# Mixer weight units worked by halves of the contraction, with attention outputs emptied by ScalarE

## What was changed

- A projection step computes all columns over one half of the contraction (k-tiles 0 to 3, then 4 to 7), waits for that half of the weights only, and both column halves gather in one bank over two steps.
- A semaphore `half_done` counts halves in place of `unit_done`, and ScalarE writes a high half again when that same half has been used.
- Branch units are loaded by column halves: each load moves, in every partition, four pieces of 256 elements instead of one of 1024. A branch step needs one half of its unit.
- The output projection goes by halves of the contraction and passes in the order high-high, high-low, low-high, with its own wait for the high and the low parts of the sum.
- ScalarE empties the attention outputs instead of DVE, ahead of its copy of the transposed attention weights.

```diff
@@ load of a mixer half
-                        sp.dma_start(raw[u % MIX_SLOTS][cut], mix_units[layer, u, :, cut[1]]
-                                     ).then_inc(mix_loaded[u % MIX_SLOTS * 2 + f], 16)
+                        if U_BR <= u < U_OUT:
+                            src = mix_units[layer, u, :, :].rearrange("p (k f c) -> p f k c", f=2, k=NB)[:, f, :, :]
+                            dst = raw[u % MIX_SLOTS][cut].rearrange("p (k c) -> p k c", k=NB)
+                        else:
+                            src, dst = mix_units[layer, u, :, cut[1]], raw[u % MIX_SLOTS][cut]
+                        sp.dma_start(dst, src).then_inc(mix_loaded[u % MIX_SLOTS * 2 + f], 16)
@@ TensorE, proj(j)
-                    last = product3(pe, bank[:, f * UC:(f + 1) * UC], operands, KD,
-                                    S["unit_hi"], S["unit_lo"], 2 * u + 1)
-                    if f == 1:
-                        last.then_inc(S["unit_done"], 1)
+                    tokens_out = U_Z <= u < U_A or u in (16, 17, 22, 23)
+                    pe.wait_ge(S["unit_hi"], j + 1)
+                    for i, (a, b) in enumerate(((0, 0), (0, 1), (1, 0))):
+                        if a:
+                            pe.wait_ge(S["unit_lo"], j + 1)
+                        for f in range(2):
+                            for k in range(4 * kh, 4 * kh + 4):
+                                if u == 0 and f == 0:
+                                    x_arrives(pe, S, a, b, k)
+                                if tokens_out:
+                                    lhsT, rhs = x[b][:, k, f * P:(f + 1) * P], w[a][:, k, :]
+                                else:
+                                    lhsT, rhs = w[a][:, k, f * P:(f + 1) * P], x[b][:, k, :]
+                                last = pe.matmul(bank[:, f * UC:(f + 1) * UC], lhsT, rhs,
+                                                 start=(kh == 0 and i == 0 and f == 0 and k == 0),
+                                                 stop=(kh == 1 and i == 2 and k == KD - 1), skip_group_check=True)
+                    last.then_inc(S["half_done"], 1)
@@ TensorE, branch(j)
-                    pe.wait_ge(S["st_lo_ready"], j // 4 + 1)
-                    for f in range(2):
-                        b = 2 * (q % 2) + f
-                        last = product3(pe, psum[j % 2][:, f * SEQ:(f + 1) * SEQ],
-                                        lambda i, l, k: (w[i][:, k, b * P:(b + 1) * P], x[l][:, k, :]), NB,
-                                        S["unit_hi"], S["unit_lo"], 2 * u + 1)
+                    pe.wait_ge(S["unit_hi"], half + 1)
+                    pe.wait_ge(S["st_hi_ready"], j // 4 + 1)
+                    for i, (a, b) in enumerate(((0, 0), (0, 1), (1, 0))):
+                        if a:
+                            pe.wait_ge(S["unit_lo"], half + 1)
+                        if b:
+                            pe.wait_ge(S["st_lo_ready"], j // 4 + 1)
+                        for f in range(2):
+                            for k in range(NB):
+                                last = pe.matmul(psum[j % 2][:, f * SEQ:(f + 1) * SEQ], w[a][:, k, f * P:(f + 1) * P],
...
+                    last.then_inc(S["half_done"], 1)
@@ TensorE, project_out(j)
-                    for t in range(TT):
-
-                        for k in range(KD):
-                            pe.wait_ge(S["acc_lo_ready"], k // 2 + 1)
-                            for i, (a, b) in enumerate(((0, 0), (0, 1), (1, 0))):
...
+                    for kh in range(2):
+                        pe.wait_ge(S["unit_hi"], 2 * u + kh + 1)
+                        for i, (a, b) in enumerate(((0, 0), (0, 1), (1, 0))):
+                            if a:
+                                pe.wait_ge(S["unit_lo"], 2 * u + kh + 1)
+                            for t in range(TT):
+                                for k in range(4 * kh, 4 * kh + 4):
+                                    pe.wait_ge(S["acc_lo_ready" if b else "acc_hi_ready"], k // 2 + 1)
...
+                        last.then_inc(S["half_done"], 1)
@@ ACT, split_hi(half)
-                            act.wait_ge(S["unit_done"], u - 1)
+                            act.wait_ge(S["half_done"], half - 3)
@@ ACT, attn(i)
+                    if i >= 3:
+                        b, hd, qt = (i - 3) // 8, (i - 3) % 8 // 2, (i - 3) % 2
+                        act.wait_ge(S["at_o_psum"], i - 2)
+                        if i == 3:
+                            act.wait_ge(S["d_out_ready"], 1)
+                        if b == 0:
+                            copy(ot[:, qt, hd, :], psum[4][:, 0:P], S["at_o_taken"])
+                        else:
+                            act.wait_ge(S["at_w_ready"], i - 2)
+                            copy(ot_b[:, qt, hd, :], psum[4][:, 0:P], S["at_o_taken"],
+                                 scale=rec_b[:, (i - 3) % 4:(i - 3) % 4 + 1])
                     if 2 <= i < ATTN + 2:
                         kw = (i % 2 + 1) * P
                         act.wait_ge(S["at_t_psum"], i - 1)
-                        if i >= 4:
-                            act.wait_ge(S["at_o_psum"], i - 3)
                         copy(wT[:, i % 2, 0:kw], psum[7][:, 0:kw], S["at_t_ready"])
@@ DVE, attn(i)
-                    if i >= 3:
-                        b, hd, qt = (i - 3) // 8, (i - 3) % 8 // 2, (i - 3) % 2
-                        o.settle()
-                        dve.wait_ge(S["at_o_psum"], i - 2)
-                        if b == 0:
-                            o.run(dve.tensor_copy(ot[:, qt, hd, :], psum[4][:, 0:P]), S["at_o_taken"])
-                        else:
-                            o.run(dve.tensor_scalar(ot_b[:, qt, hd, :], psum[4][:, 0:P],
-                                                    rec_b[:, (i - 3) % 4:(i - 3) % 4 + 1], None, ALU.mult),
-                                  S["at_o_taken"])
@@ DVE, a_sq
+                    dve.wait_ge(S["at_o_taken"], 8)
```

More of the change, by code:

```diff
@@ L305, in hybrid_trunk @@
         mixer_names = """small_loaded cdg_loaded
-            unit_hi unit_lo unit_done proj_evac st_hi_ready st_lo_ready acc_hi_ready acc_lo_ready
+            unit_hi unit_lo half_done proj_evac st_hi_ready st_lo_ready acc_hi_ready acc_lo_ready
             sp_arg sp_exp c_conv_ready c_gates_psum c_tanh c_a_t c_coef c_sqrt c_gelu_arg c_gelu_tanh
@@ L315, in hybrid_trunk @@
             at_o_taken a_ss_ready a_rs_ready a_out_ready at_oT_psum lam_arg lam_exp
-            c_out_ready oA_ready oB_ready oD_ready br_psum br_taken f_out_taken"""
+            c_out_ready oA_ready oB_ready oD_ready br_taken f_out_taken"""
         ffn_names = """unit_hi unit_lo unit_done f_tanh f_h_ready f_s_ready f_hi_ready f_lo_ready
-            down_t0 h_ready h1_psum h3_psum hT_psum u_taken fold_ready xsel_ready xsel_hi_ready xsel_lo_ready
+            h_ready h1_psum h3_psum hT_psum u_taken fold_ready xsel_ready xsel_hi_ready xsel_lo_ready
             rt_psum rt_arg rt_exp rt_member rank_psum table_ready
@@ L501, in proj @@
                 def proj(j):
-                    u, f = divmod(j, 2)
+                    u, kh = divmod(j, 2)
                     w, x = unit(u, KD), (x_hi, x_lo)
                     bank = psum[u % 2]
-                    if f == 0 and u >= 2:
+                    if kh == 0 and u >= 2:
                         pe.wait_ge(S["proj_evac"], u - 1)
[L508 to L514, removed]
-                    else:
-                        def operands(a, b, k):
-                            return w[a][:, k, f * P:(f + 1) * P], x[b][:, k, :]
-                    last = product3(pe, bank[:, f * UC:(f + 1) * UC], operands, KD,
-                                    S["unit_hi"], S["unit_lo"], 2 * u + 1)
-                    if f == 1:
-                        last.then_inc(S["unit_done"], 1)
+                    tokens_out = U_Z <= u < U_A or u in (16, 17, 22, 23)
[15 more added lines that the diff above has]
+                    last.then_inc(S["half_done"], 1)
                 def c_gates(_):
@@ L738, in branch @@
                 def branch(j):
-                    q = j % 4
-                    u = U_BR + j // 2
-                    w, x = unit(u, NB), staged[j // 4 % 2]
+                    half = 2 * U_BR + j
+                    w = [v[:, j % 2 * UNIT // 2:(j % 2 + 1) * UNIT // 2].rearrange("p (k c) -> p k c", k=NB)
+                         for v in (w_hi[pair_of(half // 2)], w_lo[pair_of(half // 2)])]
+                    x = staged[j // 4 % 2]
                     if j < 2:
@@ L747, in branch @@
                         pe.wait_ge(S["br_taken"], j - 1)
-                    pe.wait_ge(S["st_lo_ready"], j // 4 + 1)
-                    for f in range(2):
-                        b = 2 * (q % 2) + f
-                        last = product3(pe, psum[j % 2][:, f * SEQ:(f + 1) * SEQ],
-                                        lambda i, l, k: (w[i][:, k, b * P:(b + 1) * P], x[l][:, k, :]), NB,
```

(41 more changed lines are left out.)

## The computation

```python
for l in range(DEPTH):                                   # 2
    xn = rmsnorm(h, norm_mix[l])
    (aq, ak, av, bq, bk, bv, cx, cg, dq, dk, dv, dz, dbeta, da) = split_in_proj(xn @ w_in[l])
    o_a = diff_attention(...); o_b = moba_attention(...)  # 4 heads each
    o_c = rglru_mixer(...);    o_d = gated_deltanet_mixer(...)
    branches = jnp.stack([o_a, o_b, o_c, o_d], axis=2)
    y_br = jnp.einsum('bsnw,nwd->bsnd', branches, w_branch[l])
    gates = jax.nn.sigmoid(jnp.einsum('bsd,dne->bsne', xn, w_gate[l]) + b_gate[l])
    h = h + jnp.sum(gates * y_br, axis=2) @ w_out[l]
    ...
```

## The kernel as it stood

| | before |
|---|---|
| median of the runs | 2038.56 us |
| the profiled execution's own time | 2035.96 us |
| its span | 2033.9 us |
| TensorE busy | 1875.2 us (92%) |
| DVE / ACT busy | 1564.0 us (77%) / 1165.4 us (57%) |
| mean granted TensorE clock | 0.971 of full speed |
| first mixer | about 10 to 446 us |
| second mixer | about 640 to 1090 us |
| TensorE's waits in the second mixer: for low parts, high parts | 9.3, 5.9 us |
| the same for attention outputs of A, of B, for the last low parts of the sum | 6.0, 4.4, 3.5 us |

### One profiled run, no edit

One profiled execution on the slowest core, in us unless ns is written; L12 is line 12 of the kernel. 1 busy time (PEld: TensorE's weight loads), 2 busy tenths in 40 slices (PEclk: granted clock), 3 DMA queues, 4 the chain that ended last, 5 costly groups with the idle time before them and its releaser, 6 DMA issues. The chain is left out here.

```text
span 2033.9 us, 34997 instructions
## 1 busy us (share of the span) xinstructions
PE 1875.2 (92%) x13630; PEld 1740.6 (86%) x13630; DVE 1564.0 (77%) x1915; ACT 1165.4 (57%) x1372; POOL 56.6 (3%) x38
## 2 busy tenths in 40 slices
PE   7889989979998989988987898999999999999997
PEld 7889978979997889987987888998889888888885
DVE  6875565755555786567574998989999999999996
ACT  4533344434444543334432777668888878787884
POOL 0002000000000001100000000000000000000000
PEclk9999999989999999999997999999999999999999
DMA  6332333554551433233444898989999999999994
GB/s 218 124 129 95 104 115 127 173 200 166 186 203 60 149 127 120 96 112 107 156 150 192 327 366 351 360 337 379 410 407 404 421 389 421 397 411 408 412 395 193
DMA packets 84936, 503.14 MB, mean 247 GB/s; under 512 B 9424, under 2 KB 9680, under 8 KB 37584
## 3 DMA queue, kind: packets, MB, share of 16 engines
q1 hardware_dynamic: 84816, 501.49, 64.5%
HBM read 500.40 MB, written 1.05 MB: 247 GB/s over the span
## 5 line engine op out<-in xcount | busy, mean ns | idle before, releaser
L2243 DVE TENSOR_TENSOR wm_lo<-ring,wm_hi 128x2048 fp32r<-128x2048 f32 x322 | 729.1, 2283 | 3.3 <-ACT wm_hi L2070 2.5
L2070 ACT ACTIVATE wm_hi<-ring 128x2048 fp32r<-128x2048 f32 x322 | 604.7, 1911 | 8.5 <-DMA ring<-moe_units 8.2
L1079 DVE TENSOR_TENSOR w_lo<-raw,w_hi 128x1024 fp32r<-128x1024 f32 x208 | 262.2, 1266 | 172.4 <-ACT w_hi L804 171.1
L804 ACT ACTIVATE w_hi<-raw 128x1024 fp32r<-128x1024 f32 x208 | 216.8, 1054 | 279.9 <-PE banks_all L172 256.3
L1966 PE MATMUL banks_all<-wm_hi,xm 128*128 128x256 f32 x2016 | 291.1, 290 | 22.4 <-DVE xm L2227 19.6
L1966 PEld LDWEIGHTS banks_all<-wm_hi,xm 128*128 128x128 f32 x2016 | 267.3, 194 | 43.6 <-ACT wm_hi L2070 16.4
L1966 PE MATMUL banks_all<-wm_lo,xm 128*128 128x256 f32 x1792 | 257.8, 287 | 11.0 <-DVE wm_lo L2243 10.8
L172 PE MATMUL banks_all<-x_hi,w_hi 128*128 128x256 f32 x1568 | 238.6, 293 | 17.7 <-ACT w_hi L804 11.9
L1966 PEld LDWEIGHTS banks_all<-wm_lo,xm 128*128 128x128 f32 x1792 | 234.2, 194 | 16.1 <-DVE wm_lo L2243 15.4
L172 PE MATMUL banks_all<-x_hi,w_lo 128*128 128x256 f32 x1568 | 228.7, 286 | 18.1 <-DVE w_lo L1079 18.1
L172 PEld LDWEIGHTS banks_all<-x_hi,w_hi 128*128 128x128 f32 x1568 | 209.4, 196 | 26.4 <-ACT w_hi L804 12.7
(11 more groups left out here) (354 smaller groups left out, 2166.3 us busy)
## 6 DMA issues: line engine op xcount, KB each, us to landing
ring<-moe_units SPq DMA_DIRECT2D x336, 1024.0 KB, 7.8
raw<-mix_units SPq DMA_DIRECT2D x208, 512.0 KB, 3.9
work_c<-dense_units SPq DMA_DIRECT2D x16, 1024.0 KB, 4.9
raw<-dense_units SPq DMA_DIRECT2D x12, 1024.0 KB, 4.8
dcv<-dense_units SPq DMA_DIRECT2D x5, 1024.0 KB, 4.8
h<-x SPq DMA_DIRECT2D x2, 512.0 KB, 4.1
gates<-cdiag SPq DMA_DIRECT2D x2, 512.0 KB, 8.1
out<-xs SPq DMA_DIRECT2D x2, 512.0 KB, 2.6
```

The costliest lines, as they stand in the source:

```text
L804: o.run(act.activation(dst, src, ACT.Copy, scale=scale), ready)
L1079: o.run(dve.tensor_tensor(w_lo[pair_of(u)][cut], raw[u % MIX_SLOTS][cut], w_hi[pair_of(u)][cut].bitcast(F32), ALU.subtract), S["unit_lo"])
L2070: act.activation(pair_at(p, place)[0], slot_at(place), ACT.Copy).then_inc(S["unit_hi"], 1)
L2243: dve.tensor_tensor(b, slot_at(place), a.bitcast(F32), ALU.subtract).then_inc(S["unit_lo"], 1)
```

## Expected

TensorE was taken to bound the mixers, with its waiting to be won: 21.5 us a layer, 43 in both, of which three quarters, 32 us, were taken. Predicted 2006 us, range 1992 to 2024.

## On the chip

The edit saved 1.7% of the run time.

The changed kernel takes 2002.93 us (median of 4 runs, 2001.18 to 2003.45), the kernel before 2038.33 us in the same series: a ratio of 0.9828, 95% interval 0.9812 to 0.9843, or 35.4 us. The forecast was 2006 us with a range of 1992 to 2024.

What follows compares the result with a forecast made beforehand.

Steps and rivals of the forecast that it cites:

- Waits for weights in the projections: TensorE's waits for weight halves in each mixer's projections: 16.1 us becomes about 5, a gain of 11 us a layer.
- discount of a quarter: Both mixers: in-order engines give some gain back elsewhere, so three quarters of 43 us is taken, 32 us.
- the later need of the second weight half: Projections: working by halves of the contraction asks for the second weight half some 2.4 us later (20 matmuls).
- the earlier release: Projections: the first buffer half is released one half, 2.9 us, earlier.
- The attention: Attention outputs: of 10.3 us of waits for DVE's emptying of the bank, 8 us counted as won by ScalarE's copy.
- The output projection: Output projection: the new order leaves more work ahead of the last part of the sum, about 1.5 us.
- The strongest way to the other side: Branch stage: with 1 KB pieces, landing time of 3.9 us more than doubles, raw buffers run dry; 2046 us.
- The gain carries over: Stages after the mixers: the mixers' gain carries over whole to the end, because later stages only start earlier.
- less time at the lower clock: Matmuls after long waits run at half speed for a while; fewer long waits give back about 1 us a layer.

## Afterwards

### Why the prediction was right in its sum and wrong in its parts

The forecast was 2006 us; measured were 2002.93 us. The sign and the sum held. The main cause is the release of weight buffers by halves: with ScalarE waiting again for whole units, and all else of the change kept, the kernel took 2022.65 us, 19.7 us more. Some 12 us of them are found in the stretches of both mixers: 8.5 in the branches and 3.3 in the attention. Next come ScalarE's emptying of the attention outputs (12.3 us more with DVE emptying again; 9.9 us won when this was the only change) and the output projection's order (6.6 us more with the old one). The losses of 19.7, 12.3 and 6.6 us overlap: with all three undone the kernel took 2032.15 us, 29.2 us more than the changed one, not 38.6. What is left, the contraction by halves, is worth 5.4 us by itself. That the forecast came so near the measured time is in part luck, as its terms show. The parts of a mixer are told by the profiles.

- **Waits for weights in the projections.** The forecast let 16.1 us of them in each mixer shrink to about 5 and counted 11 us as won. They did shrink, to 6.3 us, but from the norm to the first attention scores the first mixer gained only 2.7 us (245.18 to 242.44 us) and the second 4.7 us (245.69 to 241.03 us). This was the step that failed. TensorE ran into the next thing of the same engine: DVE's serial chain for the delta mixer, whose last product was ready at 248.40 us before and at 248.47 us after. New waits for results of that chain (3.9, 2.6 and 2.4 us) took the place of the old ones. The forecast named such a giving back, but only as a discount of a quarter on everything; here it was three quarters of this term in the first mixer, over half in the second, and little of the others.
- **What the halves do.** The forecast put the later need of the second weight half (2.4 us) beside the earlier release (2.9 us) as if both paid. The order alone, without the release, won 5.4 us in the whole kernel, all of it ahead of the first attention scores; it brought the waits for weights there from 16.1 to 6.9 us, so that little was left for the release. The release on top of the rest was worth 19.7 us, but what the profiles show of it lies elsewhere, in the branches and the attention, for which the forecast counted nothing from it.
- **The branches.** Nothing was forecast for them, and they gained 3.9 us in the first mixer and 4.3 in the second. There TensorE had no wait for weights, which is where the forecast looked; it stood for DVE to empty a bank, five times and 2.5 us in the first mixer. With whole-unit release in this stretch alone the kernel took 2012.49 us, and the stretch went back from 48.39 to 52.68 us. The timeline puts it down to the order within DVE's program: it stood on a weight half that ScalarE wrote in pairs, while a full bank waited behind.
- **The attention.** The forecast counted 8 of 10.3 us as won. The stretch shortened by 6.85 us with the whole change and by 5.15 us when ScalarE's emptying was the only change. The other 1.7 us are the release's: with it taken out of the changed kernel the stretch took 79.64 us against 77.96. The mechanism forecast for the emptying was right, its size of 8 us too large: ScalarE's copy was done in time, and what remained of the waiting was for DVE's reading of the scores (3.9 us). The Trainium skill, page "TensorEngine Tiling (Array Packing)", section "PSUM Bottleneck", advises to share the emptying of PSUM between ScalarE and VectorE. The runs agree, with 9.9 to 12.3 us for 16 small copies in each mixer; ScalarE, at 57% busy, had the room.
- **The output projection.** Forecast were 1.5 us, the stretch gained 3.25 us: more work of TensorE stands ahead of the last parts of the sum, and the clock in the stretch was granted at 0.96 instead of 0.93. TensorE's waits in it fell from 5.1 to 3.8 us, which is near the forecast. The rest can be clock: the same instructions took 33.58 us at 0.90 in the kernel where only the emptying of the attention outputs was put back on DVE, against 31.78.
- **The loads in pieces of 1 KB.** The strongest way to the other side was that landing times would more than double. For the 16 loads that were issued around the first branches of the first mixer the median fell from 4.0 to 3.5 us, as these lines of the DMA view show, first for the kernel before and then for the one after:

```profile
raw<-mix_units SPq DMA_DIRECT2D x16, 512.0 KB, 4.0
```

```profile
raw<-mix_units SPq DMA_DIRECT2D x16, 512.0 KB, 3.5
```

  The Trainium skill, page "DMA: Bandwidth & Descriptors", section "Specifications", gives 512 B as the smallest transfer for line rate, and 1 KB is above it; the trace agrees, with those 3.5 us.
- **The gain carries over.** The forecast let it carry over whole. It does across the dense stage (198.63 and 197.75 us), but not in the profile of the expert stage, which took 4.2 us more. Of these, 2.5 us are in the router's 32 small matmuls, which took 4.47 us before and 7.00 us after, and 1.2 more come soon after; over the stage's first 34 to 38 us the granted clock was 0.56 against 0.64. Three other kernels here show the 7.00 us and lose 3.3 to 3.8 us in the expert stage: the changed one with DVE emptying, with whole-unit release, and with the old output order. The two with ScalarE's emptying as the only change, and with whole-unit release in the branches alone, took 5.1 us and lost about 1.5. The one with DVE emptying, whole-unit release and the old output order together took 4.32 us and lost 0.1. So in these profiles part of what the mixers win is lost again at a lower clock in the next stage; which part of the change does it, they do not show. Nor do the profiles say how much of it the median holds, because the profiled execution before was itself 2.4 us faster than the median.
- **Sum.** In the first mixer the true terms are 2.7, 6.85, 3.9 and 3.25 us, 16.8 with rounding, where 21.5 less a quarter, 16.1, were forecast; in the second they are 4.7, 6.75, 4.3 and 3.7 us, 19.3 with rounding. The waits for weights, 11 us forecast, were two to four times too large; the branches were missed, and the discount of a quarter did the rest. That these nearly cancelled is luck. The forecast's 1 us a mixer for less time at the lower clock was not measured by itself.

What stays open: of the 19.7 us of the release, 8.5 are in the branches (with whole-unit release there alone the kernel lost 9.6) and 3.3 in the attention. The other 8 or so lie ahead of the attention and in the output stretch, where the granted clock differs too. Two kernels that execute the same instructions up to the first attention scores, both with whole-unit release, took 246.18 and 242.78 us for them, so how much of this part is the release and how much the clock stays open.

### What to carry to other kernels

Before a wait row is counted as gain, look at what the same engine owes next: when the releasing engine runs a serial chain at the same hour, the wait moves to the chain's result (16.1 us of waits fell to 6.3, and 2.7 us were won in the first mixer). Where two engines follow a fixed program, release buffers in the grain in which the work goes round, so that no engine stands in order on a batch while a full bank waits behind it (4.3 us of 52.6 in this branch stretch). A small copy from PSUM is better on the engine whose program has the least ahead of it: here 16 copies per mixer, moved off the engine that had a weight split ahead of them, were worth 9.9 to 12.3 us. A stretch that shows no wait for the thing you change can still gain from it.

### What the runs showed of the hardware

The granted clock of a stretch is not fixed by the program. In the stretch from the delta mixer's outputs to the first attention scores, the changed kernel took 16.91 us at a granted clock of 1.00. The kernel with only its output projection in the old order runs the same code there, with the same wait of 2.4 us for DVE's result, and took 18.42 us at 0.91:

```profile
235.28:253.70 18.42, 15.98 (x123) 15.64 (x121) 13.65 (x14) 7.72 (x11) 2.86 (x2) 0.91 0.26 88
```

So 1.5 us of a single profile's stretch can be time at 1.2 GHz in place of 2.4 GHz that another execution of the same instructions does not have; differences of that size between two profiles need the timed medians beside them.

It can be more over a longer part. Two kernels that execute the same instructions from the norm to the first attention scores took 242.78 us at a granted clock of 0.97 and 246.18 us at 0.95. And after the same two waits of TensorE, 7.7 and 0.8 us with 16 transposes between them, one group of 32 matmuls of 128x8 took 4.47 us in the kernel before and 7.00 us in the changed one.
